# The last layer's product with w_out, by token in place of by feature

### What does this kernel compute?

```python
def second_block(x, norm_g, w_in, ..., w_out):
    for l in range(DEPTH_2):
        h = _rms_norm(x, norm_g[l])
        ...
        m = (jax.nn.sigmoid(g_a + b_merge[l, 0]) * y_a
             + jax.nn.sigmoid(g_f + b_merge[l, 1]) * y_f)
        x = x + m @ w_out[l]
    return x
```

### What does the change do?

In the last layer alone, w_out moves and m2 is held, so the result is by token: eight output tiles of 128 tokens by 512 features. A slab of w_out is now 512 output columns by 512 of the rows (`half_rows`): slabs one and two are the two halves of the contraction for the first 512 columns, slabs three and four for the others. Each of the four G banks holds one token tile over two slabs. TensorE turns x ahead of the product, into the S and T banks (`turn_bank`); ScalarE copies each turned bank into `K.xout`; VectorE adds the product to it there, and SP writes each 128 tokens by 512 columns (eight transfers of 256 KB). The squares, gx and sums of the last layer, the second table load, the dummy slab and the copies at the end are left out.

```diff
--- before.py
+++ after.py
@@ -74,11 +74,11 @@
 QA_MORE = QA_PIECES - 2
 WARM = 11
 J_L, JL = 57, 28
-J_END = J_L + LAYERS * JL
 G_X, G_IN, G_A, G_B, G_MERGE, G_OUT, G_MLP = 0, 8, 26, 34, 42, 74, 82
 G_L, GL = 146, 108
 F_X, F_IN, F_MERGE, F_OUT, F_MLP = 0, 8, 26, 58, 66
 F_L, FL = 130, 100
+G_LAST = G_L + (LAYERS - 1) * GL + 100
 
 H_IN, H_MERGE, H_MLP, H_L, HL = 0, 18, 26, 58, 32
 
@@ -383,6 +383,10 @@
     K.low_ok = semaphore("low_ok")
     K.ab_hi = semaphore("ab_hi")
     K.w_in_sem = [semaphore(f"slab_in{i}") for i in range(2)]
+    K.turn_full = semaphore("turn_full")
+    K.turn_out = semaphore("turn_out")
+    K.last_used = semaphore("last_used")
+    K.last_full = semaphore("last_full")
     K.biasa_in = [semaphore(f"biasa_in{i}") for i in range(2)]
     K.biasb_in = [semaphore(f"biasb_in{i}") for i in range(2)]
     K.rows_in = semaphore("rows_in")
@@ -576,6 +580,11 @@
     return (K.T + K.S)[k % 4]
 
 
+def turn_bank(K, n):
+
+    return (K.S + K.T)[n % 4]
+
+
 def program_sync(nc, sp, K):
     a = K.a
 
@@ -597,6 +606,16 @@
         def pieces(raw):
             dst = raw.rearrange("p (k n) -> p k n", k=KT)
             return [(dst[:, 0:4, :], src[:, 0:4, :]), (dst[:, 4:8, :], src[:, 4:8, :])]
+        return pieces
+
+    def half_rows(w, c, half):
+
+
+        src = w.rearrange("(k p) n -> p k n", p=P)[:, half * HALF:(half + 1) * HALF, c * SEQ:(c + 1) * SEQ]
+
+        def pieces(raw):
+            dst = raw.rearrange("p (k n) -> p k n", k=HALF)
+            return [(dst[:, 0:2, :], src[:, 0:2, :]), (dst[:, 2:4, :], src[:, 2:4, :])]
         return pieces
 
     def k_pe(w):
@@ -819,16 +838,16 @@
             slab(j0 + 13 + 3 * i, columns(w_in, MF0 + i * SCOL))
             slab(j0 + 14 + 3 * i, pair(of(a["w_attn_proj_2"]), of(a["w_fourier_proj_2"]), i * SCOL, False))
         for i in range(4):
-            slab(j0 + 24 + i, columns(of(a["w_out_2"]), i * SCOL))
-
-    slab(Num(J_END), lambda raw: [(raw[:, 0:TAB // P], a["dft_seq"][0:P, 0:TAB // P])])
+            w_out = of(a["w_out_2"])
+            slab(j0 + 24 + i, columns(w_out, i * SCOL) if l < LAYERS - 1 else half_rows(w_out, *divmod(i, 2)))
 
     os_ = K.out[0].rearrange("(t p) d -> p t d", p=P)
-    g_end = G_L + LAYERS * GL
-    for t in range(TT):
-        sp.wait_ge(K.tile_out, g_end + 2 * t + 2)
-        sp.dma_start(os_[:, t, :], K.xout[:, t, :]).then_inc(K.out_done, 16)
-    sp.wait_ge(K.out_done, 16 * TT)
+    for n in range(2 * TT):
+        c, t = divmod(n, TT)
+        cols = slice(c * SEQ, (c + 1) * SEQ)
+        sp.wait_ge(K.tile_out, G_LAST + n + 1)
+        sp.dma_start(os_[:, t, cols], K.xout[:, t, cols]).then_inc(K.out_done, 16)
+    sp.wait_ge(K.out_done, 16 * 2 * TT)
 
 
 def program_pool(nc, pool, K):
@@ -1025,7 +1044,8 @@
             mixed(K.sig2, Num(H_L + 24 + 2 * i, (l, HL)), Num(G_L + 68 + 8 * i, (l, GL)))
             for k in X_AT[i] if l == 0 else ():
                 scaled_x(k)
-        sums(Num(4, (l, 1)))
+        if l < LAYERS - 1:
+            sums(Num(4, (l, 1)))
 
 
 def sig_f(K, t):
@@ -1264,6 +1284,21 @@
     act.wait_ge(K.gain_ok, 1)
     chunk(CHUNKS - 1, True)
     stat(Num(2), Num(S_NF))
+
+    def last_out(j):
+
+
+
+        split(j + 1, Num(F_L + (LAYERS - 1) * FL + 92))
+        for n in range(2 * TT):
+            half, t = divmod(n, TT)
+            act.wait_ge(K.turn_full, n + 1)
+            nc.scalar.activation(K.xout[:, t, half * SEQ:(half + 1) * SEQ], turn_bank(K, n)[:, :],
+                                 ACT.Copy).then_inc(K.turn_out, 1)
+        act.wait_ge(K.last_used, 1)
+        split(j + 2, Num(0))
+        act.wait_ge(K.last_full, TT)
+        split(j + 3, Num(0))
 
     for l in range(LAYERS):
         j, g, f, h, s = (Num(n, (l, per)) for n, per in ((J_L, JL), (G_L, GL), (F_L, FL), (H_L, HL), (S_L, SL)))
@@ -1376,6 +1411,9 @@
             for k in X_AT[i] if l == 0 else ():
                 nc.scalar.activation(K.x[:, k, :], K.x[:, k, :], ACT.Copy,
                                      scale=K.gains[:, 2, k:k + 1]).then_inc(K.x_gain, 1)
+        if l == LAYERS - 1:
+            last_out(j + 24)
+            continue
         load_table(ACT.Sqrt)
         for i in range(4):
             split(j + 24 + i + 1, f + 92 + 2 * i)
@@ -1714,6 +1752,19 @@
     gx_lo(KT - 1, K.gains[:, 3, :], Num(2 * KT))
     stat(Num(2), Num(S_NF))
     nc.vector.tensor_copy(K.prior[:, :], K.r4[:, :]).then_inc(K.prior_ok, 1)
+
+    def last_out(j, g):
+
+
+
+        for i in range(1, 4):
+            split(j + i)
+            for t in range(TT) if i % 2 else ():
+                n = i // 2 * TT + t
+                dve.wait_ge(K.turn_out, n + 1)
+                dve.wait_ge(K.last_full, n + 1)
+                o = K.xout[:, t, i // 2 * SEQ:(i // 2 + 1) * SEQ]
+                nc.vector.tensor_tensor(o, psum(g + n)[:, :], o, ALU.add).then_inc(K.tile_out, 1)
 
     for l in range(LAYERS):
         j, g, f, h, s = (Num(n, (l, per)) for n, per in ((J_L, JL), (G_L, GL), (F_L, FL), (H_L, HL), (S_L, SL)))
@@ -1902,6 +1953,9 @@
                   Num(KT + 2 * i, (l, KT)), sig_num(l, 8 + 4 * i), i, (lambda: za_lo(HALF - 1)) if i == 0 else None)
         if l == 0:
             dve.wait_ge(K.x_fin, KT)
+        if l == LAYERS - 1:
+            last_out(j + 24, g + 100)
+            continue
         for i in range(4):
             split(j + 24 + i + 1)
             if i == 0:
@@ -1911,10 +1965,6 @@
                 if k:
                     gx_lo(k - 1, K.norm_next, Num(3 * KT, (l, KT)))
         gx_lo(KT - 1, K.norm_next, Num(3 * KT, (l, KT)))
-    g, f = Num(G_L + LAYERS * GL), Num(F_L + LAYERS * FL)
-    for k in range(2 * TT):
-        full(f + k)
-        nc.vector.tensor_copy(K.xout[:, k // 2, (k % 2) * SEQ:(k % 2 + 1) * SEQ], psum(g + k)[:, :]).then_inc(K.tile_out, 1)
 
 
 def program_pe(nc, pe, K):
@@ -2344,15 +2394,33 @@
         for i in range(4):
             merge(j + 12 + 3 * i, g + 68 + 8 * i, lambda p, k: K.v[:, p, k, :], lambda p, k: K.u[:, p, k, :],
                   branches_ready)
-        eight(j + 24, g + 100, lambda p, k: K.m2[:, p, k, :], split_ready(h + 24))
-    g = Num(G_L + LAYERS * GL)
-    for k in range(2 * TT):
-        b = bank(g + k)
-        pe.wait_ge(K.tile_out, (g if k % 2 else g - KT // 2).value())
-        for i in range(KT // 2):
-            kt = (k % 2) * (KT // 2) + i
-            mm = nc.tensor.transpose(b[:, i * P:(i + 1) * P], K.x[:, kt, (k // 2) * P:(k // 2 + 1) * P], K.ident[:, :])
-        mm.then_inc(K.tile_full, 1)
+        if l < LAYERS - 1:
+            eight(j + 24, g + 100, lambda p, k: K.m2[:, p, k, :], split_ready(h + 24))
+
+    for n in range(2 * TT):
+        half, t = divmod(n, TT)
+        if n >= 4:
+            pe.wait_ge(K.turn_out, n - 3)
+        for i in range(HALF):
+            mm = nc.tensor.transpose(turn_bank(K, n)[:, i * P:(i + 1) * P], K.x[:, half * HALF + i, t * P:(t + 1) * P],
+                                     K.ident[:, :])
+        mm.then_inc(K.turn_full, 1)
+    for i in range(4):
+        c, half = divmod(i, 2)
+        slab_ready(j + 24 + i)
+        w = K.w[:, (j + 24 + i) % 2, :, :].rearrange("p h (k n) -> p h k n", k=HALF)
+        for t in range(TT):
+            b = bank(g + 100 + c * TT + t) if half == 0 else K.G[(g + 100 + c * TT + t) % GB]
+            for k in range(HALF):
+                if c == t == 0:
+                    pe.wait_ge(K.split_lo, (h + 24 + half * HALF + k + 1).value())
+                for p, q in PASSES:
+                    mm = nc.tensor.matmul(b[:, :], K.m2[:, q, half * HALF + k, t * P:(t + 1) * P], w[:, p, k, :],
+                                          start=(half == k == p == q == 0), stop=(half == 1 and k == HALF - 1 and p == 1))
+            if half:
+                mm.then_inc(K.last_full, 1)
+        if i == 0:
+            mm.then_inc(K.last_used, 1)
 
 
 def ab_columns(half):
```

### What did one profiled run look like?

The page is one execution under the profiler, slowest core; times in us unless marked ns, Lnnn a source line. Parts: engine busy times, 40 slices in busy tenths (PEclk is TensorE's granted clock), DMA queues, the critical chain, the costliest instruction groups (busy, mean ns, idle before and its releaser), DMA issues.

```text
span 1458.0 us, 18785 instructions
## 1 busy us (share of the span) xinstructions
PE 1441.4 (99%) x7061; PEld 1205.4 (83%) x7061; DVE 796.7 (55%) x1323; ACT 620.5 (43%) x971; POOL 367.5 (25%) x368
## 2 busy tenths in 40 slices
PE   9999999999999999999999999999999999999998
PEld 7888888888888888888888888888888888888886
DVE  5648864434443434334478795443447879543344
ACT  5436862234322323234434695333333469532332
POOL 3004521012000000000407785221120778510012
PEclk9999999999999999999999999999999999999999
DMA  5564333323322322322241123223224112323321
GB/s 195 85 126 119 104 109 93 109 87 106 107 87 87 116 87 89 112 86 88 71 137 47 30 63 109 87 87 116 87 76 134 51 33 55 109 87 104 99 88 58
DMA packets 160496, 135.64 MB, mean 93 GB/s; under 512 B 35928, under 2 KB 153952, under 8 KB 160416
## 3 DMA queue, kind: packets, MB, share of 16 engines
q1 hardware_dynamic: 160256, 134.50, 31.0%
q10 hardware_dynamic: 160, 0.07, 0.0%
HBM read 124.26 MB, written 2.92 MB: 87 GB/s over the span
## 4 chain that ended last, share of the span: by engine, by line
PE 93%; DVE 4%; ACT 1%; POOL 1%; issue 1%; DVEq 0%; ACTq 0%; POOLq 0%
PE G L1942 75%; PE G L1924 3%; PE S L1924 3%; PE T L2033 3%; PE G L2057 2%; PE G L2064 2%; PE G L2154 1%; DVE sq L1533 1%; POOL t L853 1%; PE G L2330 1%; PE G L2108 1%; PE G L1990 1%; ACT w L1053 1%; POOL z L949 0%; PE G L2160 0%
## 5 line engine op out<-in xcount | busy, mean ns | idle before, releaser
L1942 PE MATMUL G<-gx,w 128*128 128x512 f32 x2928 | 671.9, 390 | 1.3 <-DVE w L1396 1.3
L1942 PEld LDWEIGHTS G<-gx,w 128*128 128x128 f32 x2928 | 549.0, 188 | 116.7 <-DVE w L1396 1.7
L1396 DVE TENSOR_TENSOR w<-raw,w 128x2048 fp32r<-128x2048 f32 (+3 forms) x110 | 249.9, 2272 | 222.7 <-ACT w L1053 222.5
L1053 ACT ACTIVATE w<-raw 128x2048 fp32r<-128x2048 f32 (+2 forms) x112 | 207.8, 1855 | 126.4 <-PE G L1942 109.6
L1942 PE MATMUL G<-kvb,w 128*128 128x512 f32 x960 | 218.4, 389 | 0.0
L1942 PEld LDWEIGHTS G<-kvb,w 128*128 128x128 f32 x960 | 180.2, 188 | 37.4
L853 POOL TENSOR_TENSOR t<-t,rden 128x512 f32<-128x512 f32 (+2 forms) x128 | 108.8, 852 | 113.5 <-DVE rden L1539 111.4
L895 POOL TENSOR_TENSOR t<-sig 128x512 f32<-128x512 f32 x24 | 35.3, 1472 | 335.4 <-DVE sig L1607 335.4
L1670 DVE TENSOR_TENSOR x<-G,x 128x512 f32<-128x512 f32 x56 | 38.6, 688 | 115.3 <-PE G L1942 115.3
L993 POOL TENSOR_TENSOR sumsq_f<-sumsq_f,sq_f 128x512 f32<-128x512 f32 x7 | 9.1, 1295 | 333.5 <-ACT sq_f L1083 333.5
L1942 PE MATMUL G<-m,w 128*128 128x512 f32 x384 | 87.4, 389 | 0.0
(11 more groups left out here) (254 smaller groups left out, 1786.9 us busy)
## 6 DMA issues: line engine op xcount, KB each, us to landing
raw<-in_w_in SPq DMA_DIRECT2D x98, 512.0 KB, 7.1
raw<-in_w_up SPq DMA_DIRECT2D x32, 512.0 KB
raw<-in_w_down SPq DMA_DIRECT2D x32, 512.0 KB
raw<-in_w_out SPq DMA_DIRECT2D x24, 512.0 KB
raw<-in_w_attn_proj SPq DMA_DIRECT2D x8, 512.0 KB
raw<-in_w_fourier_proj SPq DMA_DIRECT2D x8, 512.0 KB
biasb<-bias_rows SPq DMA_DIRECT2D x24, 128.0 KB
xin<-in_x SPq DMA_DIRECT2D x4, 512.0 KB, 6.3
```

The lines of the kernel that those rows point to most:

```text
L1053: nc.scalar.activation(high, cut(K.raw[:, j % 2, 0:n]), ACT.Copy).then_inc(K.w_hi, 1)
L1396: nc.vector.tensor_tensor(low, cut(K.raw[:, s, 0:n]), high.bitcast(F32), ALU.subtract).then_inc(K.w_lo, 1)
L1942: mm = nc.tensor.matmul(b[:, :], w(p, k), x(q, k), start=(k == i == 0), stop=(k == kts - 1 and i == len(PASSES) - 1))
```

### How fast was the old version?

| what | value |
|---|---|
| runs | 1456.83, 1459.45, 1459.44 us; median 1459.44 us |
| span of the profiled execution | 1458.0 us (no device time of its own is printed beside it) |
| TensorE busy | 1441.4 us, 99% |
| VectorE busy | 796.7 us, 55% |
| ScalarE busy | 620.5 us, 43% |
| GpSimd busy | 367.5 us, 25% |

### What did the forecast say?

TensorE, busy for 99% of the span, was taken as the bound. Tail -7.9, opening +7.65, middle wait +3.15 and clock +1.7 gave +4.6 us, so 1464.0 us, slower, with a range of 1460.6 to 1467.4.

### Did it help?

Run time stayed within half a per cent, up by 0.41%.

The changed kernel takes 1465.62 us (median of 5 runs, 1463.18 to 1465.92) against 1459.36 for the kernel before (5 runs, 1456.83 to 1459.45): 6.3 us more. The ratio is 1.0041, with a 95% interval of 1.003 to 1.0053. The profiled execution took 1465.71 on the device and 1463.9 in its span, 1.8 between them.

The account below looks back on a forecast made before the run.

Parts of the forecast that it names:

- The tail: Behind the product: old copies and norm work go, one add and a 256 KB transfer remain; gain 7.9 us.
- Rival C: Last output transfer lands in 1.9 us or less and the clock stays up: not slower, +2.6 or less; chance 0.10.
- The opening: Ahead of the product: 32 transposes of x, late groups waiting for ScalarE's copies in program order; cost 7.65 us.
- The wait in the middle: Between the product's halves: TensorE waits for slab three's low part, queued on VectorE behind four adds; cost 3.15 us.
- The pace of the product: The 192 matmuls keep their shapes and pace; no difference taken, at most +1.0 us for all.
- The clock: TensorE's clock falls at the opening's idle stretch and often at the middle one; 1.7 us together, between 0 and 5.
- the price of a fall: Each fall of TensorE's clock costs 1.6 us, from twelve matmuls taking 4.58 against 3.00 at the start.
- rival B: Transposing counts as idle, so the clock is down from the opening far into the product: +7.9, 1467.3 us; chance 0.12.
- the offset between span and device time: Whole kernel: the median of device times taken as 1.4 us above the profiled span, known to some 2 us.
- Rival A: The clock stays up in both idle stretches: +2.9, 1462.3 us, on the edge of slower; chance 0.22.
- The prediction's discount: Clock falls in the opening and middle come partly while TensorE waits or turns, costing less: 1.7 us together.

Follow-up runs that it names:

- e6: The changed kernel with unread matmuls in both TensorE idle times, fourteen in the opening and twelve before the wait for slab three: 1462.14 us, ratio 1.0015.
- e2: The changed kernel with ScalarE's copies of the turned banks moved ahead of the last high part of m2 and slab two's split: 1458.65 us, ratio 0.9997.
- e1: The changed kernel with VectorE making slab three's low part ahead of the four adds: 1460.48 us, ratio 1.001.
- e5: The changed kernel with twelve unread matmuls on TensorE in front of its wait for slab three: 1464.0 us, ratio 1.0025.
- e8: e3 with 64 more unread transposes in front of the eighth group of transposes: 1459.94 us, ratio 1.0009.
- e3: The changed kernel with both reorderings, ScalarE's copies moved earlier and slab three's low part ahead of the adds: 1454.94 us, ratio 0.9967.

### Why was the prediction right?

**The tail** (gain foretold 7.9, measured 8.1): right, and the landing of a lone 256 KB was 2.0 against 2.2 taken. Rival C asked for 1.9 or less with the clock up; it did not come to that, though its direction was right.

**The opening** (7.65 foretold, 7.51 with the clock up in e6, 8.08 in the changed kernel): the chain over VectorE, GpSimd, ScalarE's high part, its split and its first copy stands in the rows to within 0.2 (copies foretold from 1408.10, found at 1407.93, in an execution that ran 0.12 ahead). e2 shows that ScalarE's order was all of the 4.7 us beyond the transposing, the clock's part included.

**The wait in the middle** (3.15 foretold, 3.14 measured): right, and e1 takes it away with one line moved.

**The pace of the product**: taken as unchanged. At full clock the halves took 21.92 to 21.97 in e2 and e6, from the start to the last add less 0.20, against 21.76: 0.4 in all, within the +1.0 allowed.

**The clock** (1.7 foretold, about 3.1 measured) is the term that was mis-sized. Over the sum's own figures the changed kernel shows 0.43 in the opening, 1.17 in the first half and 1.75 in the second, 3.35 together; of this 0.4 is the pace of the product, and the opening had been put 0.14 too long, which leaves 3.1. The traces say the same: from the first transpose to the end of the product it is 57.66 in the changed kernel and 54.57 in e6. The medians say 1.6 for the second fall (e5) and 3.5 for both (e6). The prediction had the price of a fall right, 1.6, and counted on both falls, but discounted them for falling partly into idle time, by an amount for which it had no row. In the profiled execution neither did to any extent: the first came 1.15 after TensorE was at work again (1408.56 to about 1409.7), the second as it started again (from about 1437). With 3.1 in place of 1.7 and the other terms as measured the sum is +6.0, as in the table above, and the medians are 6.3 apart. The measured +6.3 lies as far from the forecast's +4.6 as from rival B's +7.9, so it is the rows and e8, and not the number, that decide between the two: the clock was back at 1.00 from 1413.2 on, and transposing did not lower it. I had also given the offset between span and device time as 1.4; it was 1.8, which moves the time of neither kernel against the other.

Rival A, that the clock stays up, is e6: 2.6 us, a ratio whose interval spans 1.0006 to 1.0024, at the edge as foretold, though it took added matmuls to keep the clock up.

### What carries over to other kernels?

When a change takes work off the engines that are not the bound, ask first what it puts in the program order of each: here the same instructions in another order were 10.7 us apart, and the one that lost had two operations (a copy, a low part) queued behind something that they did not need. In four of five profiled cases an idle time of 3 to 4 us on TensorE was followed by a fall of the clock, which cost about 1.6 us more, so count both, and look at the granted clock behind every new wait. And separate "dropped work" from "new order" when both come in one change: the first was worth 2.3 to 2.5 us by itself.

### What did the runs show of the hardware?

**The fall is not certain.** The middle wait of 3.05 us was followed by 0.50 in the changed kernel and by 1.00 in e2's profile:

```profile
1425.60:1428.60 3.00, 0.00 (x0) 0.00 (x0) 2.90 (x3) 1.91 (x1) 0.00 (x0) 1.00 0.23 87
1428.70:1450.60 21.90, 21.90 (x96) 17.89 (x96) 4.17 (x4) 0.00 (x0) 0.00 (x0) 1.00 0.09 36
```

Of five idle times of 3.05 to 3.70 us in these profiles this is the only one without a fall (the others: both in the changed kernel, the opening in e1 and in e5). What decides between the two was not tried.

Nor is the price of a fall fixed. Two runs of e2 have a mean clock of 1.00, as two of e3 have, and are 3.0 slower than those (1455.7 and 1455.9 against 1452.7 and 1452.9), which is the wait alone. The other nine of e2 are 3.3 to 4.6 slower than e3's other four (median 1455.1), so what the clock took behind the wait was 0.3 to 1.6, in eight of the nine under 1.3. The prediction's discount may fit these runs, but their traces are not there to show where the clock fell.

**The first 15 us split the runs into groups.** The kernel before shows the clock at 0.50 from 10.6 to 13.9 us, and so, within a microsecond or two, do all the profiled executions but e2's. That one has 1.00 in that stretch, behind the same idle time of 1.88, and reaches the end of the last merge 2.9 us earlier than the kernel before:

```profile
4.00:14.00 10.00, 7.98 (x49) 6.69 (x48) 5.35 (x10) 5.12 (x10) 0.29 (x1) 1.00 1.02 379
```

The fall is not all of it. TensorE's first matmuls, ahead of any fall in the rows, in the kernel before and then in e2 with the twelve that follow the idle time:

```profile
1.08 5.06 PE L2160 MATMUL G<-ones 128*128 128x128 f32 x22 [1.08 <-POOL ones L836]
...
1.09 4.09 PE L2212 MATMUL G<-ones 128*128 128x128 f32 x22 [1.09 <-POOL ones L855]
...
8.42 3.01 PE L2206 MATMUL G<-gx,w 128*128 128x512 f32 x12 [1.88 <-DVE w L1442]
```

e2 starts the twelve 1.2 earlier (8.42 against 9.65), mostly by the quicker 22, and does them in 3.01 against 4.58, another 1.6. What makes the first 22 quicker in one execution than in another, no run shows; the granted clock stands at 1.00 in both.

The 28 runs of the kernel before fall into groups with a gap between them: six from 1456.9 to 1457.4, with a mean clock of 1.00 in five of the six, and the others from 1458.9 up, with 0.999 or 0.998; four of those lie above 1460.8, for which I have no explanation. Those of e3 do so too, 1452.7 to 1452.9 and 1454.9 to 1455.2. So a median of few runs of such a kernel can be off by 2 us, depending on how many of them had the slower start.

**Idle-time work pays.** Twenty-six matmuls whose results are thrown away made the kernel 3.1 us (by the traces) to 3.5 us (by the medians) faster, by holding the clock over two waits that they did not lengthen.
